# Expert results stored by tile and gathered by token, in place of scattered by token and read back in order

### Which function is being tuned?

```python
def _hier_moe(h, ...):                       # h: 512 tokens x 1024
    combine = grp_weight[:, :, None] * within    # 16 weights per token, two of them not zero
    out = zeros_like(xt)
    for g in range(4):                       # 4 groups of 4 experts, hidden width 256
        a = einsum('td,edh->teh', xt, w_exp_gate[e])
        u = einsum('td,edh->teh', xt, w_exp_up[e])
        hid = silu(a) * u * combine[:, g, :, None]
        out = out + einsum('teh,ehd->td', hid, w_exp_down[e])
    ...
x = x + _hier_moe(_rmsnorm(x, norm_ffn_g), ...)
return _rmsnorm(x, final_norm_g)
```

### What does the change do?

Lanes that are not in use now carry index 0 and are transferred as any other, without a check of bounds. ScalarE stores each expert's whole tile to `y_dram` in slot order; `y_dram` has 23 x 128 rows in place of 1024, and GpSimd writes zeros to the 7 further tiles early in the kernel. The list of destinations and its products are gone; the tokens' slots are kept as integers, and at the end GpSimd gathers the results by them.

```diff
-        y_dram = dram("y_dram", (2 * S, D), F32)
+        y_dram = dram("y_dram", (SLOTS, D), F32)       # SLOTS = (NE + NOV) * P
 # SyncE, at the end
-            for i in range(NB):
-                for c in range(2):
-                    t0 = S * c + P * i
-                    sp.dma_start(gathered(i, c), y_dram[t0:t0 + P, :]).then_inc(back_in[i], 16)
 # GpSimd, after its first memsets
+            for t in range(NE, NE + NOV):
+                for half in range(2):
+                    pool.dma_start(y_dram[t * P:t * P + P, 512 * half:512 * half + 512], zeros[:, :]
+                                   ).then_inc(filled, 16)
...
-            indices(tokid[:, 0, :], NB, [[P, NB]], -EMPTY, 0, 7)
+            indices(tokid[:, 0, :], NB, [[P, NB]], 0, 0, 7)
...
             for e in range(NE):
                 if e >= 2:
                     pool.wait_ge(e_tp, rows_use(e - 2, 0) + 2)
-                gather_rows(xg[:, e % 2, :], ids[:, e:e + 1], xg_in[e % 2])
-                if e == 3:
-                    pool.wait_ge(dst_ready, 1)
-                if e >= 4:
-                    scatter_expert(e - 4)
-            for e in range(NE - 4, NE):
-                scatter_expert(e)
+                pool.indirect_dma_start(out=xg[:, e % 2, :], out_offset=None, in_=h2_dram[:, :],
+                                        in_offset=bass.IndirectOffsetOnAxis(ap=ids[:, e:e + 1], axis=0)
+                                        ).then_inc(xg_in[e % 2], 16)
+            pool.wait_ge(filled, 16 * 2 * NOV)
...
+            for par in range(2):
+                pool.wait_ge(y_out[par], 8 * NE)
+            for i in range(NB):
+                for c in range(2):
+                    pool.indirect_dma_start(out=gathered(i, c), out_offset=None, in_=y_dram[:, :],
+                                            in_offset=bass.IndirectOffsetOnAxis(ap=slot_i[:, c, i:i + 1], axis=0)
+                                            ).then_inc(back_in[i], 16)
 # ScalarE, store_y
                 ins.then_inc(y_done, 1)
+                act.wait_ge(y_done, expert(r, i) + 1)
+                dst = y_dram.rearrange("(t p) d -> t p d", p=P)[bass.ds(expert(r, i), 1)]
+                act.dma_start(dst.rearrange("a p d -> (a p) d"), y_sb[:, r % 2, :]).then_inc(y_out[r % 2], 16)
 # VectorE
-            dve.tensor_scalar(ids[:, :], bank[3][:, 0:nt], float(EMPTY), None, ALU.add).then_inc(ids_ready, 1)
-            dve.tensor_scalar(second[:, :, :], in_tile[:, NB:2 * NB, :], float(S), None, ALU.mult
-                              ).then_inc(onehot_ready, 1)
+            dve.tensor_copy(ids[:, :], bank[3][:, 0:nt]).then_inc(ids_ready, 1)
...
-                dve.wait_ge(dst_mm, 1)
-                dve.tensor_scalar(dst_i[:, :], bank[7][:, 0:nt], float(EMPTY), None, ALU.add).then_inc(dst_ready, 1)
+                link(dve.tensor_copy(slot_i[:, :, :], rw[:, 8:10, :]))
 # TensorE
-            pe.wait_ge(onehot_ready, 6)
-            for n in range(2 * NB):
-                for part in range(2):
-                    pe.matmul(bank[7][:, 0:NT], in_lane[:, n, :], part_id[:, part, n, :],
-                              start=(n + part == 0), stop=False)
-            for n in range(NB):
-                ins = pe.matmul(bank[7][:, 0:NT], in_lane[:, NB + n, :], second[:, n, :], start=False,
-                                stop=(n == NB - 1))
-            ins.then_inc(dst_mm, 1)
```

More of the change, by code:

```diff
@@ L45 @@
 NOV = (2 * S - NE) // P
-NT = NE + NOV
-EMPTY = 4096
+SLOTS = (NE + NOV) * P
 BIG = 1e30
@@ L432, in build @@
         ovint = sb(ffn, "ovint", [P, NOV + 1], I32)
-        dst_i = sb(ffn, "dst_i", [P, NT], I32)
+        slot_i = sb(ffn, "slot_i", [P, 2, NB], I32)
         lane = sb(ffn, "lane", [P, P])
@@ L439, in build @@
         tiles = sb(ffn, "tiles", [P, 2, 2 * NB])
-        second = sb(ffn, "second", [P, NB, NT], BF16)
-        ids = sb(ffn, "ids", [P, NT], I32)
+        ids = sb(ffn, "ids", [P, NE + NOV], I32)
         ov_id = sb(ffn, "ov_id", [P, 1], I32)
@@ L451, in build @@
         w_landed = [sem(f"w_landed{i}") for i in range(NRAW)]
-        (rows_zero, rows_in, small_in, zeroed, const_ready, master_ready, cw_used, hi_done, lo_done,
+        (rows_zero, rows_in, small_in, filled, zeroed, const_ready, master_ready, cw_used, hi_done, lo_done,
          proj_done, proj_act, proj_dve, tp_done, tp_act, tp_dve, tp_hi, sc_done, shifted, exp_done, o_done,
@@ L456, in build @@
          m_split, out_mm, out_blocks, nq_ready, nq_hi, nk_hi_done, link_dve) = [sem(n) for n in (
-             "rows_zero rows_in small_in zeroed const_ready master_ready cw_used hi_done lo_done "
+             "rows_zero rows_in small_in filled zeroed const_ready master_ready cw_used hi_done lo_done "
              "proj_done proj_act proj_dve tp_done tp_act tp_dve tp_hi sc_done shifted exp_done o_done "
@@ L463, in build @@
          rt_act, rt_dve, lgT_ready, lgT_done,
-         logits_mm, lg_centered, lg_exp, sel_ready, pos_mm, onehot_ready, ids_mm, ids_ready, dst_mm, dst_ready, ov_ready,
+         logits_mm, lg_centered, lg_exp, sel_ready, pos_mm, onehot_ready, ids_mm, ids_ready, ov_ready,
          fconst, e_hi, e_lo, e_used, e_tp, e_tp_hi, e_tp_free, sil_done, hid_done, y_done, acc_done,
@@ L468, in build @@
              "rt_act rt_dve lgT_ready lgT_done "
-             "logits_mm lg_centered lg_exp sel_ready pos_mm onehot_ready ids_mm ids_ready dst_mm dst_ready ov_ready "
+             "logits_mm lg_centered lg_exp sel_ready pos_mm onehot_ready ids_mm ids_ready ov_ready "
              "fconst e_hi e_lo e_used e_tp e_tp_hi e_tp_free sil_done hid_done y_done acc_done "
@@ L732, in _ @@
                     sp.dma_start(mraw[2].rearrange("p (k n) -> p k n", n=D), src).then_inc(v_in, 16)
-                sp.wait_ge(v_out, 16 * NOV)
-            for par in range(2):
-                sp.wait_ge(y_out[par], 8 * NE)
-            for i in range(NB):
-                for c in range(2):
-                    t0 = S * c + P * i
-                    sp.dma_start(gathered(i, c), y_dram[t0:t0 + P, :]).then_inc(back_in[i], 16)
             for i in range(NB):
@@ L844, in _ @@
             pool.wait_ge(h2_out, 16 * NB)
[L846 to L858, removed]
             for e in range(NE):
@@ L875, in _ @@
                     pool.wait_ge(v_id, j + 1)
-                    gather_rows(xg[:, 0, :], ov_id[:, :], v_gath)
-                    pool.wait_ge(v_ev, 2 * j + 2)
-                    scatter_rows(y_sb[:, 0, :], dst_i[:, NE + j:NE + j + 1], v_out)
+                    pool.indirect_dma_start(out=xg[:, 0, :], out_offset=None, in_=h2_dram[:, :],
+                                            in_offset=bass.IndirectOffsetOnAxis(ap=ov_id[:, :], axis=0)
+                                            ).then_inc(v_gath, 16)
                 pool.wait_ge(v_out, 16 * NOV)
+            for par in range(2):
[5 more added lines that the diff above has]
+                                            ).then_inc(back_in[i], 16)
             for i in range(NB - 1):
@@ L1128, in _ @@
                     act.activation(sil[:, 0, :], bank[0][:, 0:EH], ACT.Silu).then_inc(v_sil, 1)
+                    act.wait_ge(v_ev, 2 * (j + 1))
+                    dst = y_dram.rearrange("(t p) d -> t p d", p=P)[bass.ds(j + NE, 1)]
+                    act.dma_start(dst.rearrange("a p d -> (a p) d"), y_sb[:, 0, :]).then_inc(v_out, 16)
             def scale_rows(i):
```

### What did one profiled run look like?

One profiled execution on the slowest core, in us unless ns is written; L12 is line 12 of the kernel. 1 busy time (PEld: TensorE's weight loads), 2 busy tenths in 40 slices (PEclk: granted clock), 3 DMA queues, 4 the chain that ended last, 5 costly groups with the idle time before them and its releaser, 6 DMA issues.

```text
span 774.5 us, 10069 instructions
## 1 busy us (share of the span) xinstructions
PE 684.1 (88%) x3405; PEld 540.9 (70%) x3405; DVE 428.2 (55%) x866; ACT 361.8 (47%) x613; POOL 111.0 (14%) x120
## 2 busy tenths in 40 slices
PE   1999989999999999999999999999629999999800
PEld 1886867766778788787887888786328888887600
DVE  4613755632454454454534434532477999998736
ACT  4433454421433343343443222431538999987614
POOL 7200000000000000002201112140221222221112
PEclk9999998999999999999999999999959999999965
DMA  8432310054211220210202121447749999999562
GB/s 273 97 108 56 109 54 1 1 164 135 70 54 55 78 73 1 82 55 27 84 28 96 55 95 55 164 162 230 264 145 351 328 324 317 322 322 308 215 239 110
DMA packets 86357, 110.56 MB, mean 143 GB/s; under 512 B 10178, under 2 KB 72741, under 8 KB 86309
## 3 DMA queue, kind: packets, MB, share of 16 engines
q1 hardware_dynamic: 81124, 99.45, 38.8%
q0 software_dynamic: 4608, 8.40, 3.0%
q10 hardware_dynamic: 576, 2.10, 0.7%
HBM read 105.73 MB, written 12.58 MB: 153 GB/s over the span
## 4 chain that ended last, share of the span: by engine, by line
PE 77%; DMA 8%; DVE 8%; ACT 3%; issue 3%; SPq 0%; DVEq 0%; POOLq 0%; ACTq 0%
PE bank L1665 19%; PE bank L1667 18%; PE bank L1666 18%; PE bank L1788 5%; PE bank L1776 3%; PE bank L1761 3%; DMA raw_a<-in_w_exp_up 2%; PE bank L1861 2%; PE bank L1967 1%; PE bank L1756 1%; DVE x L1631 1%; DVE m_lo L1431 1%; DMA raw<-in_w_exp_down 1%; DMA raw_c<-in_w_exp_up 1%; PE bank L1797 1%
## 5 line engine op out<-in xcount | busy, mean ns | idle before, releaser
L1665 PE MATMUL bank<-hT_hi,w_hi 128*128 128x512 f32 (+1 forms) x384 | 153.5, 400 | 0.7 <-DVE w_lo L1314 0.7
L1667 PE MATMUL bank<-hT_hi,w_lo 128*128 128x512 f32 (+1 forms) x384 | 150.3, 391 | 0.0
L1666 PE MATMUL bank<-hT_lo,w_hi 128*128 128x512 f32 (+1 forms) x384 | 150.1, 391 | 0.0
L1314 DVE TENSOR_TENSOR w_lo<-raw,w_hi 128x1024 fp32r<-128x1024 f32 (+2 forms) x68 | 81.2, 1196 | 121.7 <-ACT w_hi L968 121.6
L968 ACT ACTIVATE w_hi<-raw 128x1024 fp32r<-128x1024 f32 (+2 forms) x68 | 67.2, 991 | 46.6 <-PE bank L1667 39.6
L1665 PEld LDWEIGHTS bank<-hT_hi,w_hi 128*128 128x128 f32 (+1 forms) x384 | 71.9, 187 | 16.2 <-DVE w_lo L1314 1.0
L1667 PEld LDWEIGHTS bank<-hT_hi,w_lo 128*128 128x128 f32 (+1 forms) x384 | 71.6, 187 | 16.5
L1666 PEld LDWEIGHTS bank<-hT_lo,w_hi 128*128 128x128 f32 (+1 forms) x384 | 71.8, 187 | 15.0
L992 ACT ACTIVATE prob<-prob,negmax 128x128 f32<-128x128 f32 (+1 forms) x80 | 44.9, 562 | 75.3 <-DVE negmax L1273 75.0
L1273 DVE CUSTOM_DVE_ANT_0 prob<-bank,master 128x128 f32<-128x128 f32 (+1 forms) x80 | 39.2, 490 | 69.3 <-PE bank L1756 28.8
L802 POOL TENSOR_SCALAR master<-dist 128x512 f32<-128x512 f32 x10 | 14.9, 1493 | 342.2 <-DVE negmax L1273 342.2
(11 more groups left out here) (315 smaller groups left out, 1303.4 us busy)
## 6 DMA issues: line engine op xcount, KB each, us to landing
raw<-in_w_in SPq DMA_DIRECT2D x22, 1024.0 KB, 5.7
raw_c<-in_w_exp_down SPq DMA_DIRECT2D x10, 512.0 KB, 6.4
raw<-in_w_exp_gate SPq DMA_DIRECT2D x9, 512.0 KB, 4.9
raw<-in_w_exp_up SPq DMA_DIRECT2D x9, 512.0 KB, 6.7
raw<-in_cmp_w SPq DMA_DIRECT2D x4, 1024.0 KB, 5.5
raw<-in_w_out SPq DMA_DIRECT2D x4, 1024.0 KB, 5.2
raw_a<-in_w_exp_gate SPq DMA_DIRECT2D x8, 512.0 KB, 5.0
raw_a<-in_w_exp_up SPq DMA_DIRECT2D x8, 512.0 KB, 6.9
```

The lines of the kernel that those rows point to most:

```text
L1314: dve.tensor_tensor(piece_split(w_lo, a), piece_raw(a), piece_split(w_hi, a).bitcast(F32), ALU.subtract).then_inc(lo_done, 1)
L1665: pe.matmul(out_, a_hi, b_hi, start=start, stop=False)
L1666: pe.matmul(out_, a_hi, b_lo, start=False, stop=False)
L1667: return pe.matmul(out_, a_lo, b_hi, start=False, stop=stop)
```

### What were the times without the change?

| | us |
|---|---|
| median of 3 runs | 773.57 (770.55 to 776.32) |
| profiled execution, its own time | 776.32 |
| its span in the profile | 774.5 |
| TensorE, matmuls busy | 684.1 (88%) |
| VectorE busy | 428.2 (55%) |
| ScalarE busy | 361.8 (47%) |
| GpSimd busy | 111.0 (14%) |
| bytes moved | 110.56 MB, mean 143 GB/s |

### What happened to the run time?

The edit cost 1.6% of the run time.

The changed kernel takes 787.1 us (median of 4 runs, 780.0 to 787.8) against 773.3 us of the kernel before, on the same chip: ratio 1.016, 95% interval 1.012 to 1.020. The profiled execution spans 784.5 us.

The account below looks back on a forecast made before the run. The prediction took TensorE and the weight-load transfers together to bound the expert stage, with extra bytes delaying the last load. Sum: 773.6 + 15 (loads) - 2 (end) = 786.6 us; predicted 786 us, range 774 to 798.

Parts of the forecast that it names:

- TensorE and the transfers lie close together: Expert stage: TensorE gapless from 650 to 700 us, DMA engines busy 0.95 to 0.98; slower loads move the end.
- 8.4 MB more are 23 us of DMA time: Expert stage: every tile moves all 128 rows, 8.4 MB more, nearly all ahead of the last weight load; 23 us.
- the last weight load comes 12 to 18 us later: Expert stage: with little unused DMA time and little catching up by TensorE, the last load is 12 to 18 us later.
- The price of 2.8 us a megabyte: Gathers and scatters before: 8.40 MB on the software queue took 23.2 us of all engines, 2.8 us a MB.
- the room: Expert stage: the DMA engines have some 6 us unused, which can take part of the extra bytes.
- ScalarE issues the stores at no cost: Expert stage: 16 plain stores, about 0.4 us of issue each, on ScalarE busy 22.2 to 23.1 of 25 us; no term.
- the end gains about 2 us: End of the kernel: last store lands sooner and the gathers stay hidden, about 2 us gained.
- the gathers on GpSimd stay hidden behind VectorE: End: eight gathers issued at 1.01 us each instead of 0.43 us by SyncE, hidden by VectorE's 2.5 us per pair.
- Its first half: End: the last store should land some 2 us sooner than issue plus 4.14 us of the scatter.
- the zeros cost 0 to 1 us: Early in the kernel: 3.7 MB of zeros meet a DMA share of 0.79 falling to 0.43; 0 to 1 us.
- The rival: Expert stage: DMA busy time is waiting and absorbs the bytes; shorter end and less starvation count, 770 us; no separate chance.
- The count of products for the destinations, 24: Behind the first gather, off the path: the change removes 24 small TensorE products for the destinations.

### Why was the prediction right, and which of its steps missed?

The prediction was 786 us, range 774 to 798, with a chance of 0.67 for slower by over 1%; measured were 787.1 us and 1.6%. The main cause of the outcome is the one it was built on: the 8.4 MB moved for lanes not in use slow the weight loads of the expert stage. With the gathers bounded again, which takes half of these bytes away, the kernel took 780.1 us; with only half of the columns stored, which takes the other half away, it took 779.2 us; and with both 772.3 us, level with the 772.7 us of the kernel before in the same set of runs, although everything else of the change was still in.

Point by point:

- That TensorE and the transfers lie close together, so that what slows the loads moves the end: this held. The chain of waits entered the weight loads at 644.7 us where it was 683.6 us, and TensorE was idle for 3.6 and 4.6 us in two stretches of 25 us that had no gap.
- That 8.4 MB more are 23 us of DMA time, 6 us of which find unused room, so that the last weight load comes 12 to 18 us later: the mechanism held, the size came out lower. From the first gather to the last load's landing it was 152.0 us before and 163.4 us after, so 11.4 us, just under that range. The price of 2.8 us a megabyte was sound: what the changed kernel moved from 600 us to the last load, 352 GB/s, is 2.8 us a megabyte too. What was mis-sized is the room, taken as the time in which the engines were not busy. From 600 us to the last load the kernel before moved 321 GB/s at a busy share of 0.95, the changed kernel 352 GB/s at 1.01. At 352 GB/s the 39.5 MB of before would have needed 112 of its 123 us, so the room was about 11 us by this estimate, and not 6. A busy share near 1 was no measure of the last bit of room. The Trainium skill, page DMA: Bandwidth & Descriptors, section Bandwidth, puts the ceiling of the 16 ports at 435 GB/s and has 425 GB/s for one 16 MB transfer; by the first figure, 325 GB/s is three quarters of it. That there was room left agrees with the trace; that ceiling itself no run here reaches.
- That ScalarE issues the stores at no cost (the sum has no term for it): this held for the bulk and missed in a small part. With half of the columns stored in as many stores the kernel gave back 7.9 us, so the bytes cost and not the issue. But behind the last load ScalarE's next work waits for the issue of a store twice, and the last eviction comes 16.0 us after that load's landing in place of 14.9 us: 1.1 us.
- That the end gains about 2 us, as the gathers on GpSimd stay hidden behind VectorE: this step missed. Its first half was right: from the last eviction to the landing of the results it was 4.9 us and is 2.7 us. But the reads were not hidden. Landing to end grew from 31.6 to 34.4 us, and with plain reads by SyncE in their place, of the rows in order, it was 31.6 us again. GpSimd issues a gather every 1.25 us, where the prediction had 1.01 us. VectorE's 2.5 us per pair covers a pair's 2.5 us of issue only once it is running: the first addition waits for GpSimd's start, for two issues in a row and for the longer landing, 1.9 us, and GpSimd's own multiplication queues behind all eight gathers and collides with an addition, 1.1 us. So the end as forecast, 2 us less, came out 0.6 us more.
- That the zeros cost 0 to 1 us: no cost can be told from the runs; without them the ratio to before is 1.018 in place of 1.016.
- The rival, that busy time is waiting and absorbs the bytes (770 us): partly true of the mechanism, as the rate rose by a tenth, but far from all of it.
- The count of products for the destinations, 24, is 20 by the diff and the trace; nothing hangs on it.

The forecast of 13 us thus came about as +11.4 us to the last weight load, +1.1 us from there to the last eviction, -2.2 us on the landing of the results, and +2.8 us at the end, 13.1 us in all. The way to the outcome was forecast; that the total came within 1 us is luck, as the three errors (15 in place of 11.4, nothing in place of 1.1, -2 in place of +0.6) cancel.

### What carries over to other kernels?

A gather or scatter that skips the lanes not in use is also a saving of bytes: with tiles half full, making the transfer plain doubles it, and in a stage whose loads come one landing after another those bytes are paid for in full view, here 7 to 8 us for each 4.2 MB. Count bytes per stage before putting a simpler transfer in the place of a sparse one, and compare them with what the stage could move at its busiest: at a busy share of 0.95 it moved 321 GB/s, and when asked for more it moved 352 GB/s. The price of a megabyte could be read from busy time, the room that was left could not. A short issue on an engine that is nearly full is not free either, where that engine's next work is on the path. When the issue of eight transfers moves to an engine that also has compute in the same stretch, look at that engine's order too: the first of them sets when the next stage starts, and whatever stands behind the last is late.

### What did the runs show of the hardware that was not expected?

The 14 writes of zeros on GpSimd's queue let the first transposes begin 1.4 us sooner, a lead that was gone by 190 us. They occupy GpSimd for 8.9 us from 7.66 us on, and so push its selections on the constants behind VectorE's scaling of x. VectorE's line of the kernel without them (start us, us, instruction), then that of the changed kernel:

```profile
7.80 0.47 DVE L1152 TENSOR_TENSOR stat<-stat 128x1 f32<-128x1 f32 x1
...
10.23 0.56 DVE L1152 TENSOR_TENSOR stat<-stat 128x1 f32<-128x1 f32 x1
```

```profile
7.66 0.16 DVE L1157 TENSOR_TENSOR stat<-stat 128x1 f32<-128x1 f32 x1
...
9.79 0.16 DVE L1157 TENSOR_TENSOR stat<-stat 128x1 f32<-128x1 f32 x1
```

The same multiplication of one column takes 0.16 us beside GpSimd's descriptors and 0.47 or 0.56 us beside its selections, with which it ends when one of them ends. Four multiplications of this kind are slowed without the zeros, to 0.32 to 0.56 us; two that begin 0.1 us before the end of a selection are not. The Trainium skill, page SBUF — State Buffer, section Who interferes with whom, says that a VectorE instruction with two inputs in SBUF contends with a GpSimd instruction that reads SBUF, and that the later one waits; the trace agrees for these four, with 0.2 to 0.4 us of waiting each.

Reading the same 4 KB row for all unused lanes of a tile is not told apart from reading different rows by the runs: ratio 1.016 in both kernels, and 6.6 and 6.5 us from the issue of a gather to its landing. The one trace of each leaves up to some 3 us of the kernel's time open, as the expert stage was 182.1 us with one row and 178.4 us with different ones.
